# Six high-part buffers and six front slots, with four steps of a hybrid recurrent layer put elsewhere

### Which function is being tuned?

```python
def _layer(x, st, p):
    xn = rmsnorm(x, p['norm_mix_g'])
    proj = (xn @ p['w_in'] + p['b_in']).astype(f32)
    gq, gk, gv, gg, ga, mu, mi, mf, mo, rx, ry, gates = jnp.split(proj, _offsets(IN_SIZES), axis=-1)
    ...
    o, gS_new = gla_chunked(q, k, v, lg, gS.astype(f32))
    o_gla = head_rmsnorm(o.reshape(B, L, GLA_V), p['gla_norm_g'], GLA_HEADS) * jax.nn.silu(gg)
    mcv, mconv_new = causal_dwconv(mu, mconv.astype(f32), ...)          # width 4
    mcv = jax.nn.silu(mcv)
    ...                                                                  # block-diagonal q, k, v
    hm, mC_new, mn_new, mm_new = mlstm_chunked(mq, mk, mvv, mi, jax.nn.log_sigmoid(mf), ...)
    o_m = head_rmsnorm(hm.reshape(B, L, M_WIDTH), p['mlstm_norm_g'], M_HEADS) * jax.nn.sigmoid(mo)
    xc, rconv_new = causal_dwconv(rx, rconv.astype(f32), ...)            # width 4
    ...
    hr, rh_new = rglru(xc, r_g, i_g, p['rglru_lambda'], rh.astype(f32))
    o_r = hr * jax.nn.gelu(ry)
    g3 = jax.nn.sigmoid(gates).reshape(B, L, N_BRANCH, D_MODEL)
    mix = (g3[:, :, 0] * (o_gla @ wb[:GLA_V]) + g3[:, :, 1] * (o_m @ ...) + g3[:, :, 2] * (o_r @ ...))
    x = (x.astype(f32) + mix @ p['w_out'].astype(f32)).astype(dt)
    xn2 = rmsnorm(x, p['norm_ffn_g'])
    u = (xn2 @ p['w_up']).astype(f32)
    uc, fconv_new = causal_dwconv(u, fconv.astype(f32), ...)             # width 3
    u_a, u_b = jnp.split(uc, 2, axis=-1)
    x = (x.astype(f32) + (jax.nn.gelu(u_a) * u_b) @ p['w_down'].astype(f32)).astype(dt)
```

### What was edited?

`HS` goes from 5 to 6 and `SLOTS` from 7 to 6; both buffers have 4 KB per partition. The GLA norm follows job mu2 in place of mu3, the decay series follows mu0 in place of mu2, and the RG-LRU taps stand ahead of the mLSTM steps behind gg0 and ry0. The first quarter of x is issued ahead of the first weight unit, the constants two units later, the bias row `bv` goes with them, and the GpSimd queue issues the mixer's inputs one job later. ACT and DVE take the first part of x ahead of the first unit's split. Some units of up and down change between DVE and POOL.

```diff
@@ -107,13 +107,13 @@
         "br": 4 * CW4, "out": CW4 * KD, "up": CW4 * KD, "down": CW4 * NF}
 
 UB = 8
-SLOTS = 7
+SLOTS = 6
 
 Extra = namedtuple("Extra", "job unit slots opener sem count")
 EXTRA = (Extra(("ry", 0), 2, 4, ("gg", 0), "job", JOBS.index(("rx", 3)) + 1),
          Extra(("br", 2), 0, 3, ("gate", 4), "cno", 1), Extra(("out", 0), 2, 3, ("br", 0), "o", 3))
 OPENS = [None] * SLOTS + [e for e in EXTRA for _ in range(e.slots)]
-HS = 5
+HS = 6
 DOWN_FIRST = 5
 UNIT0, OWNER = {}, []
 for _n, (_what, _i) in enumerate(JOBS):
...
@@ -174,8 +174,8 @@
         return ("pool", "dve")[u % 2]
     if what == "up":
         k = u - UNIT0[JOBS[OWNER[u]]]
-        return "dve" if k == 2 and u > UNIT0["up", 1] or k == 1 and u < UNIT0["up", 2] else "pool"
-    return "pool" if what == "down" and u - UNIT0["down", 0] in (0, 1, 3, 4, 6) else "dve"
+        return "dve" if k == 0 and u > UNIT0["up", 1] or k == 1 and u < UNIT0["up", 2] else "pool"
+    return "dve" if what == "down" and u - UNIT0["down", 0] not in (1, 2, 4, 5) else "pool"
 
 
 
...
@@ -187,10 +187,10 @@
 
 STEPS = {
     "small0": [("ms", 0)], "k1": [("rcol", 0)], "q0": [("a2", 0)], "v0": [("qturn", 0), ("glog", 0), ("gexp", 0)], "v2": [("gkt", 0), ("mrows", 0)], "v4": [("mrowt", 0)],
-    "mu0": [("gS", 0), ("mconv", 0)], "mu1": [("go", 0), ("mconv", 1)], "mu2": [("xown", 0), ("mconv", 2), ("lam", 0)],
-    "mu3": [("mconv", 3), ("gstate", 0), ("gnorm", 0)], "rx1": [("mown", 0)], "rx2": [("mtok", 0), ("mtok", 1)],
-    "rx3": [("mtok", 2), ("mtok", 3)], "gg0": [("mC", 0), ("rgc", 0), ("rgc", 1)],
-    "ry0": [("turn", 0), ("mnum", 0), ("rgc", 2), ("rgc", 3)], "mo0": [("mnorm", 0), ("rgg", 0)],
+    "mu0": [("gS", 0), ("lam", 0), ("mconv", 0)], "mu1": [("go", 0), ("mconv", 1)], "mu2": [("xown", 0), ("mconv", 2), ("gnorm", 0)],
+    "mu3": [("mconv", 3), ("gstate", 0)], "rx1": [("mown", 0)], "rx2": [("mtok", 0), ("mtok", 1)],
+    "rx3": [("mtok", 2), ("mtok", 3)], "gg0": [("rgc", 0), ("rgc", 1), ("mC", 0)],
+    "ry0": [("rgc", 2), ("turn", 0), ("mnum", 0), ("rgc", 3)], "mo0": [("mnorm", 0), ("rgg", 0)],
     "gate0": [("turn", 1), ("rgg", 1)], "gate1": [("rgg", 2), ("turn", 2)],
     "gate2": [("acts", 0), ("gfin", 0), ("gfin", 1), ("rgg", 3), ("rgx", 0)],
     "gate3": [("mst", 0), ("rgh", 0), ("sigm", 0), ("sigm", 1)], "gate4": [("rgs", 0), ("gfin", 2)],
...
@@ -476,13 +476,14 @@
 
 
             for u in range(UNITS):
-                if u == 1:
-                    for q in range(4):
+                if u < 2:
+                    for q in (0,) if u == 0 else (1, 2, 3):
                         sp_.dma_start(xr[:, 2 * q:2 * q + 2, :], io["x"][:, 2 * q:2 * q + 2, :]).then_inc(s(f"x_in{q}"), 16)
-                if u == 2:
+                if u == 4:
                     sp_.dma_start(con[:], io["con"]).then_inc(s("consts_in"), 16)
                     sp_.dma_start(valid[:], io["valid"]).then_inc(s("consts_in"), 16)
                     sp_.dma_start(wa2[:], io["wa2"]).then_inc(s("consts_in"), 16)
+                    sp_.dma_start(bv[:], io["bv"].partition_broadcast(P)).then_inc(s("consts_in"), 16)
                 if BEFORE[u] is not None:
                     sp_.wait_ge(s("unit_read"), BEFORE[u] + 1)
                 elif OPENS[SLOT[u]] is not None:
...
@@ -634,7 +635,7 @@
 
             def a2(_):
                 pe.wait_ge(s("small_ev"), 2)
-                pe.wait_ge(s("consts_in"), 48)
+                pe.wait_ge(s("consts_in"), 64)
                 pe.wait_ge(*job_done(1))
                 for j in range(2):
                     w = wa2[:, j * P:(j + 1) * P]
...
@@ -907,12 +908,13 @@
             act.wait_ge(s("warm"), 1)
             root_table(2)
             first = rounded_at(-1)
-            split(first[0:1])
             act.wait_ge(s("par_in"), 16)
             for k in range(KD):
                 if k % 2 == 0:
                     act.wait_ge(s(f"x_in{k // 2}"), 16)
                 func(xnh[:, k, :], xr[:, k, :], ACT.Copy, scale=par_("g1", k)).then_inc(s("xnh"), 1)
+                if k == 0:
+                    split(first[0:1])
                 if k % 2:
                     func(xsq[:, k - 1, :], xr[:, k - 1, :], ACT.Square)
                     func(xsq[:, k, :], xr[:, k, :], ACT.Square).then_inc(s("sq"), 1)
...
@@ -1238,14 +1240,15 @@
                 v.tensor_tensor(xsq[:, k, :], xsq[:, k - 1, :], xsq[:, k, :], ALU.add).then_inc(s("pairs"), 1)
 
             first = rounded_at(-1)
-            split_lo(v, dve.wait_ge, first[0:1], "dve")
             for k in range(KD):
                 xn_left(k)
+                if k == 0:
+                    split_lo(v, dve.wait_ge, first[0:1], "dve")
                 if k in (3, 5, 7):
                     pair(k - 2)
             pair(KD - 1)
             split_lo(v, dve.wait_ge, first[1:3], "dve")
-            dve.wait_ge(s("consts_in"), 48)
+            dve.wait_ge(s("consts_in"), 64)
             for r in range(2):
                 half, raw_rv = slice(r * HT, (r + 1) * HT), bank(4 + r)[:, 0:HT]
                 dve.wait_ge(s("std"), r + 1)
...
@@ -1470,6 +1472,7 @@
                 n = 4 + i
                 a, row = acc[:, n % 2, 0:CONV], rrow[:, i, :]
                 dve.wait_ge(s("tap0"), n + 1)
+                dve.wait_ge(s("oconv"), 2)
                 for t in range(1, CW - 1):
                     then(tap(a, row, slice(t, t + CONV), par_("rcw", 4 * t + i), a))
                 w, t = par_("rcw", 4 * (CW - 1) + i), CW - 1
...
@@ -1734,24 +1737,23 @@
             g.memset(rkeep[:, PRE:SEQ:CK], 0.0)
             g.memset(rkeep[:, SEQ:T:LS], 0.0)
             g.memset(keep[:, SEQ:T:LS], 0.0)
-            pool.wait_ge(s("job"), 1)
-            pool.dma_start(bv[:], io["bv"].partition_broadcast(P)).then_inc(s("mixer_in"), 16)
+            split(rounded_at(-1)[0:3])
+            pool.wait_ge(s("xnl"), KD)
+            pool.wait_ge(s("pairs"), KD // 2)
+            then(g.tensor_tensor(xno[:], xr[:, :, own], spread(par_("g1", 0, KD), OWN), ALU.mult))
+            g.memset(mrow[:, :, 0:CW - 1], 0.0)
+
+            def state_in(row, name):
+                return g.tensor_copy(row[:, :, CW - 1 + SEQ:ROW - LS], par_(name, 0, 12).rearrange("p (i w) -> p i w", w=CW - 1))
+
+            state_in(mrow, "mconv").then_inc(s("pads"), 1)
+
+            split(rounded_at(-1)[3:])
+            pool.wait_ge(s("job"), 2)
             pool.dma_start(ss[:], io["ss"]).then_inc(s("mixer_in"), 16)
             pool.dma_start(wm[:], io["wm"]).then_inc(s("mixer_in"), 16)
             pool.dma_start(bd[:], io["bd"]).then_inc(s("mixer_in"), 16)
             pool.dma_start(cs[:], io["cs"]).then_inc(s("mixer_in"), 16)
-            split(rounded_at(-1)[0:3])
-            then(g.tensor_tensor(xno[:], xr[:, :, own], spread(par_("g1", 0, KD), OWN), ALU.mult))
-            pool.wait_ge(s("xnl"), KD)
-            pool.wait_ge(s("pairs"), KD // 2)
-            g.memset(mrow[:, :, 0:CW - 1], 0.0)
-
-            def state_in(row, name):
-                return g.tensor_copy(row[:, :, CW - 1 + SEQ:ROW - LS], par_(name, 0, 12).rearrange("p (i w) -> p i w", w=CW - 1))
-
-            state_in(mrow, "mconv").then_inc(s("pads"), 1)
-
-            split(rounded_at(-1)[3:])
 
             def mrowt(_):
 
```

More of the change, by code:

```diff
@@ L695, in go @@
                 pe.wait_ge(s("sg"), 1)
-                pe.wait_ge(s("mixer_in"), 80)
+                pe.wait_ge(s("mixer_in"), 64)
                 for h in range(H):
@@ L1284, in job @@
                 elif what == "v":
-                    dve.wait_ge(s("mixer_in"), 80)
                     m = GROUPS[i][1] if i < NG else OWN
@@ L1439, in gstate @@
                 dve.wait_ge(s("sg"), 1)
-                dve.wait_ge(s("mixer_in"), 80)
+                dve.wait_ge(s("mixer_in"), 64)
                 for w, src in ((0, sg), (1, ss)):
@@ L1754, in _ @@
             split(rounded_at(-1)[3:])
+            pool.wait_ge(s("job"), 2)
+            pool.dma_start(ss[:], io["ss"]).then_inc(s("mixer_in"), 16)
+            pool.dma_start(wm[:], io["wm"]).then_inc(s("mixer_in"), 16)
+            pool.dma_start(bd[:], io["bd"]).then_inc(s("mixer_in"), 16)
+            pool.dma_start(cs[:], io["cs"]).then_inc(s("mixer_in"), 16)
             def mrowt(_):
```

### What does the profiler show before the change?

The page is one execution under the profiler, slowest core; times in us unless marked ns, Lnnn a source line. Parts: engine busy times, 40 slices in busy tenths (PEclk is TensorE's granted clock), DMA queues, the critical chain, the costliest instruction groups (busy, mean ns, idle before and its releaser), DMA issues.

```text
span 375.4 us, 5004 instructions; the slowest of 8 cores (369.2 to 375.4 us)
## 1 busy us (share of the span) xinstructions
PE 350.9 (93%) x1774; PEld 237.2 (63%) x1774; DVE 257.4 (69%) x479; ACT 215.5 (57%) x349; POOL 118.7 (32%) x78
## 2 busy tenths in 40 slices
PE   7799999999996999979999999998799999899991
PEld 7799786789996997755355433344354555445550
DVE  1788579845689644698972893648357787679881
ACT  2954761514424424444758941438589888787951
POOL 1043200100002021560441000338686878677000
PEclk9899999899998799996999999999999999999998
DMA  7998400701311115798788789999999999999800
GB/s 195 326 266 285 141 1 2 215 10 56 113 56 58 56 58 172 277 224 242 202 249 292 227 248 306 350 333 365 291 306 344 338 340 344 316 348 323 295 16 30
DMA packets 22737, 80.86 MB, mean 215 GB/s; under 512 B 2862, under 2 KB 3134, under 8 KB 22642
## 3 DMA queue, kind: packets, MB, share of 16 engines
q1 hardware_dynamic: 21928, 77.14, 64.1%
q0 software_dynamic: 784, 3.40, 3.5%
HBM read 79.35 MB, written 1.19 MB: 215 GB/s over the span
## 4 chain that ended last, share of the span: by engine, by line
PE 69%; DVE 12%; DMA 7%; ACT 6%; POOL 2%; issue 2%; SPq 0%; DVEq 0%; ACTq 0%
PE ps L533 54%; DMA raw<-w 5%; DVE acc L1458 4%; DVE wlo L456 3%; POOL wlo L456 2%; DMA xr<-x 2%; ACT whi L904 2%; PE ps L786 2%; PE ps L547 1%; PE ps L753 1%; PE ps L683 1%; PE ps L737 1%; PE ps L739 1%; PE ps L561 1%; ACT xnh L915 1%
## 5 line engine op out<-in xcount | busy, mean ns | idle before, releaser
L456 POOL TENSOR_TENSOR wlo<-raw,whi 128x1024 fp32r<-128x1024 f32 x42 | 104.7, 2510 | 105.3 <-ACT whi L904 105.3
L904 ACT ACTIVATE whi<-raw 128x1024 fp32r<-128x1024 f32 x100 | 102.0, 1053 | 23.7 <-DMA raw<-w 17.9
L456 DVE TENSOR_TENSOR wlo<-raw,whi 128x1024 fp32r<-128x1024 f32 x58 | 87.1, 1526 | 28.2 <-ACT whi L904 26.7
L533 PE MATMUL ps<-xnh,whi 128*128 128x258 f32 x176 | 38.3, 301 | 3.2 <-DVE xnl L1232 3.1
L533 PE MATMUL ps<-xnl,whi 128*128 128x258 f32 x176 | 36.6, 291 | 0.0
L533 PE MATMUL ps<-xnh,wlo 128*128 128x258 f32 x176 | 36.5, 290 | 0.0
L533 PE MATMUL ps<-whi,xn2h 128*70 128x512 f32 x66 | 30.4, 460 | 3.3 <-POOL wlo L456 1.7
L533 PEld LDWEIGHTS ps<-xnh,whi 128*128 128x128 f32 x176 | 28.7, 197 | 4.4 <-DVE xnl L1232 3.6
L533 PEld LDWEIGHTS ps<-xnh,wlo 128*128 128x128 f32 x176 | 28.5, 198 | 0.0
L533 PEld LDWEIGHTS ps<-xnl,whi 128*128 128x128 f32 x176 | 28.5, 198 | 0.0
L533 PE MATMUL ps<-raw,xno 128*70 128x512 f32 x64 | 28.0, 593 | 0.0
(11 more groups left out here) (339 smaller groups left out, 641.1 us busy)
## 6 DMA issues: line engine op xcount, KB each, us to landing
raw<-w SPq DMA_DIRECT2D x139, 512.0 KB, 14.2
xr<-x SPq DMA_DIRECT2D x4, 516.0 KB, 10.1
gates<-bgate POOLq DMA_DIRECT2D x1, 840.0 KB, 12.5
wm<-wm POOLq DMA_DIRECT2D x1, 768.0 KB, 10.5
o_C<-cno SPq DMA_DIRECT2D x1, 516.0 KB
bd<-bd POOLq DMA_DIRECT2D x1, 512.0 KB, 11.9
con<-con SPq DMA_DIRECT2D x1, 455.5 KB, 10.7
xo<-xo POOLq DMA_DIRECT2D x1, 280.0 KB, 8.5
```

The lines of the kernel that those rows point to most:

```text
L456: eng.tensor_tensor(wlo[SLOT[u]], raw[SLOT[u]], whi[:, PLACE[u] % HS].bitcast(F32), ALU.subtract)\
L533: ins = mm(*args, **flags)
L904: func(whi[:, j % HS], raw[SLOT[u]], ACT.Copy).then_inc(s("hi"), 1)
```

### How fast was the old version?

| | before |
|---|---|
| time, median of 3 | 379.85 us |
| profiled execution, its own time | 377.21 us |
| its span, slowest core (all cores 369.2 to 375.4) | 375.4 us |
| PE busy | 350.9 us (93%) |
| DVE busy | 257.4 us (69%) |
| ACT busy | 215.5 us (57%) |
| POOL busy | 118.7 us (32%) |
| granted TensorE clock, by core | 0.966 to 0.979 |

### What did the forecast say?

TensorE, busy for 93% of the span, was taken to bound the kernel. Gains of 4.6, 1.4 plus 0.5, and 1.5 us made 8.0; less 2.5 left 5.5 of 379.5, so 374.0 us, between 368.5 and 379.5.

### Faster or slower?

The edit cost 2.6% of the run time.

The changed kernel takes 389.45 us (median of 4, 388.38 to 390.61). Over the kernel before the ratio is 1.0263, with a 95% interval of 1.0211 to 1.0316: slower by about 10 us. Prediction: 374.0 us, range 368.5 to 379.5.

A forecast was written before the change was run, and what follows sets the result against it.

The forecast's parts named there:

- og should be ready when TensorE comes ... 4.6 us: mLSTM projections: earlier GLA norm and decay series end TensorE's 2.9 us wait and half the clock loss, 4.6 us together.
- RG-LRU taps ahead of the mLSTM products ... half of that wait, 1.4 us, and a little clock, 0.5 us: At 167 to 170 us: this and a sixth high-part buffer halve TensorE's 2.7 us low-part wait; 1.4 us plus 0.5 clock.
- the order turned round I expect TensorE's first product 1.5 us earlier: Kernel start: first quarter of x no longer issued behind a 512 KB weight unit; first product 1.5 us earlier.
- six front slots instead of seven shorten the lead of the loads ... I take 2.5 us back: Loads: shorter lead, constants landing close to the first root, and DMA saturated in the last third; 2.5 us lost.
- My strongest way to the other side: Gated projections: one slot less, TensorE waits for weights, stream saturates 1.5 us late or more; 382 us; over 2% slower 0.07.

### Why was the prediction wrong?

**The main cause.** The kernel became slower because the seventh front slot went while the RG-LRU taps were moved ahead of the mLSTM products. With the rest of the change in place (but five high-part buffers and the old rule for which engine makes a low part), six slots took 384.33 us and seven 373.12, on one chip. With six slots in the whole change, the old order of taps alone took it from 389.45 to 378.40 us, or from 1.0263 to 1.0059 of the kernel before. Each of the two undoes most of the loss; they bite together.

**How it works.** With seven slots unit 22, the second of the `ry` projection, takes the slot of the third RG-LRU projection's weights. With six it takes that of the fourth, which comes free only as `gg` begins (144.6 us; SyncE issued it at 145.0). SyncE issues in order, so the units behind it wait too, although their extra slots were open from the end of the fourth projection, before the last token projections that began at 140.94. ScalarE splits in order: it stood 7.3 us for raw units between 146 and 157 us, and in the kernel before not at all. Its first taps and its copy `cp` come behind these splits. DVE then worked 9.1 us at the taps before it made `qn` (the decayed mLSTM query times the carried normalizer), and TensorE stood 8.8 us for `qn`. With seven slots and the new order `qn` came only 0.2 us late: the new order had used up all the slack, so nearly the whole delay reached TensorE. In the kernel before `qn` was ready over 4 us early. The granted clock fell to 0.50 of 2.4 GHz, which is 1.2 GHz, while TensorE stood, and for a ten-us window in which TensorE was busy for 9.39 us it stayed there: 4.7 us of full-clock work. TensorE ran again from 170.6 us, and the clock was back at 2.4 GHz only at 182. That the fall goes with the idle stretch agrees with the Trainium skill (TensorE: Matmul & The Clock Gate, Part 1), where the gate follows how busy TensorE has been of late.

**Point by point.**

- "og should be ready when TensorE comes ... 4.6 us" (the GLA norm and the decay series made one job earlier): the wait of 2.9 us is gone, and the window's clock went from 0.66 to 1.00. The trace gives 5.7 us: at the GLA products of the sample group (79.32 us before, 83.48 after) the changed kernel was 4.2 us behind, and at the mLSTM token projections (132.9 before, 131.4 after) 1.5 us ahead. But part of this is luck. The ten low parts of q, mu and rx that moved from DVE to POOL had no term in the prediction. With the two steps moved, seven slots and these ten back on DVE, the stretch took 50.8 us on average over the cores, against 53.2 before and 48.1 after, and TensorE stood 2.6 us for DVE at another place of it. With seven slots, five buffers and the ten on POOL it took 48.1 as well. The moved steps thus bring about 2.4 us there, and the moved low parts about 2.7.
- "RG-LRU taps ahead of the mLSTM products ... half of that wait, 1.4 us, and a little clock, 0.5 us": this step failed. I looked only at the wait that the old order caused, and not at whom the new order would make wait. From the token projections to the mLSTM norm 9.4 us were lost instead of 1.9 won. With seven slots the step was sound: the new order took 373.01 us and the old one 377.11 and 377.86, and this stretch took 41.1 us instead of the 44.6 before.
- "the order turned round I expect TensorE's first product 1.5 us earlier" (the first quarter of x ahead of the first weight unit): failed too. ScalarE had x at 7.92 us instead of 9.63, but the first weight unit now landed at 9.52, where its split had begun at 6.35 before. TensorE's first product came at 12.00 us instead of 11.2, and over the eight cores at 10.5 to 12.6 instead of 9.6 to 11.8. It needs both inputs, and the order only changed which comes last.
- "six front slots instead of seven shorten the lead of the loads ... I take 2.5 us back" (for this, the later constants and the busy stream together): right in kind and over four times too small; the slot alone measured 11.2 us. I priced it as a unit's transfer (1.5 us) and TensorE's wait for weights. In the traces it works through ScalarE, which hands the lateness on to work that has nothing to do with that unit. My strongest way to the other side had named the late units, at 382 us; to more than 2% slower I gave a chance of 0.07.
- Not seen: the sixth buffer lets one split more stand ahead of `xn2`, the second norm, behind the output projection. TensorE waited 5.1 us there instead of 1.6, and also with six slots and six buffers put alone into the kernel before. With six slots and five buffers it waited 1.6. From mLSTM norm to up projection the changed kernel lost 4.9 us. It won back 1.2 us by the last matmul (367.4 us before, 379.0 after). In the whole time the sixth buffer with its engine choice is a small part of the loss: with six slots and five buffers the ratio was 1.0213, against 1.0263, and the intervals overlap.
- Not seen either: the early 4.2 us. At the GLA products of the sample group the average over the cores was 78.1 us before and 82.0 after, or 81.5 with the old order of taps. With seven slots and five buffers, and all else as changed, it was 78.8, and 78.7 with the old order of taps. So the two buffer counts cost about 3 us there. With the ten low parts back on DVE as well it was 79.7 to 81.2 in three runs: the moved loads seem to cost 1.6 us or more, and the low parts made by POOL to give most of it back.

What stays open: by which wait the buffer counts cost those 3 us, and which of the two does. Each of these averages is from one execution, in which the cores differ by up to 6.7 us. The counts alone in the kernel before gave 79.4 us, so they cost less without the rest of the change. What the order of x, of the constants and of the mixer's inputs each do was not tried.

### What carries over to other kernels?

Where an engine does its list in order, price a lost buffer by what stands behind the first late item in that list, not by the item's own transfer: here a unit of 1.5 us (512 KB at the 340 GB/s of the last third) cost 11.2 us through work for another matmul. A step moved forward to feed one consumer moves another step back; look up how much slack that one has left: `qn` had over 4 us before and none after. And when the depth of a pipeline changes, tables that assign its items to engines change with it: with five buffers and the choice for six, or the reverse, nine or eight waits added up to 10.8 and 10.6 us. When such a table is rewritten, list its result for every item: here a new `else` moved ten units that the change did not name.

### What did the runs show of the hardware?

DVE's taps are slow beside a split on POOL. In the changed kernel two taps took 1.54 us (from 159.43) with POOL idle, and 3.31 us (from 164.33) while POOL's timeline has splits from 161.64 to 166.29. The copy of `qn` took 0.43 us in the kernel before and 2.00 us in the run of seven slots, in which POOL had a split from 162.38 to 164.92:

```profile
162.56 0.43 DVE L1503 TENSOR_TENSOR pt<-arg,ps 70x280 f32<-70x280 f32 x1
163.22 2.00 DVE L1507 TENSOR_TENSOR qn<-qw,cp 128x264 f32<-128x264 f32 x1 [0.22 <-DVE pt L1503]
```

The Trainium skill (SBUF — State Buffer, Who interferes with whom) has it that a DVE instruction with two SBUF inputs contends with a GpSimd instruction that reads SBUF, for one pair of ports that a single instruction holds at a time. The traces agree: the added time, 1.6 to 2.1 us, is under one POOL split of 2.5 us. The line above `qn` agrees too: `pt` reads one of its inputs from PSUM, and kept its 0.43 us beside the same split. In the kernel before, two taps from 161.44 took 5.64 us beside two POOL splits (161.37 to 166.52), which is 4.1 us more than alone, and the low part for which TensorE then waited 2.7 us stood behind them on DVE. So the split of units between DVE and POOL also decides how long the taps are.
